# Softmax path of a fused encoder layer: chained minimum, splits behind exponentials and divisions, a dummy exponential

## The edit

In `shift_b` the second piece's minimum starts from the first piece's result, so the separate two-operand minimum (80 small instructions and the wait before each) is gone. In each unit's last gap, every weight split beyond the first row of that gap now stands behind the unit's two exponentials on ScalarE, and behind its divisions on GpSimd; with `gap_rows` as it is this concerns the split at row 8 and the one at row 12 of each pair. At the first row of each pair ScalarE runs an exponential of one spare column. A wait on `k_zeroed` orders the first gate projection behind the memset of the spare columns.

```diff
--- before.py
+++ after.py
@@ -208,6 +208,11 @@
     return 4 if 0 <= s < len(OUT_FILL) and OUT_FILL[s] else 0
 
 
+def softmax_gap(u, b):
+
+    return u >= 0 and b == len(gaps(u)) - 1
+
+
 def norm_cuts(u):
 
     g, t = unit(u)[2], unit(u)[1]
@@ -366,6 +371,7 @@
     gate_ring = [raw[:, 1 + 2 * (i // 2), 256 * (i % 2):256 * (i % 2) + 256] for i in range(GATE_SLOTS)]
     keysT = [of_room(9732, 1280), of_room(6948, 1600)]
     vals = [of_room(11012, 1280).rearrange("p (b d) -> p b d", d=P), of_room(10756, 1664).rearrange("p (b d) -> p b d", d=P)]
+    spare = of_room(13956, 2)
     pT = [[raw[:, 2, :]] * 2, [raw[:, 3, :], of_room(13444, 512)]]
     wide = raw[:, 1:3, :].rearrange("p a b -> p (a b)")
     p_rows = [[[of_room(12292 + 264 * (2 * s + h), 264) for h in range(2)] for s in range(2)],
@@ -972,6 +978,8 @@
             if c == 0:
                 if zi == 0:
                     act.wait_ge(kt_stored.sem, kt_stored.at(16 * KT_STORES))
+                if zi == 1:
+                    act.wait_ge(k_zeroed.sem, k_zeroed.at(1))
                 if zi == 2:
                     act.wait_ge(kv_stored.sem, kv_stored.at(16 * KV_STORES))
                 if zi % 2 == 1 and pair:
@@ -1043,18 +1051,24 @@
                     gate_load_next(KT * (body + 1) + 2 * step - 2)
                     gate_load_next(KT * (body + 1) + 2 * step - 1)
                 ends = []
-                for j in gap_rows(u, b):
+                late = softmax_gap(u, b)
+                for i, j in enumerate(gap_rows(u, b)):
+                    if i == 1 and late:
+                        exp(u, 0)
+                        exp(u, 1)
                     if j % WCH == 0:
                         f = 2 * WCH * (body + 1) + j // WCH
                         if f + 1 < CHUNKS:
                             hi_qg(f + 1)
                         else:
                             hi_out(0)
+                    if j == 0 and body >= 0:
+                        act.activation(spare[:, 1:2], spare[:, 0:1], ACT.Exp)
                     if body == -1 and j % 2 == 1:
                         gate_load_next(j // 2)
                     if j % KT == KT - 1:
                         ends.append(2 * body + 2 + j // KT)
-                if u >= 0 and b == len(gaps(u)) - 1:
+                if late and len(gap_rows(u, b)) == 1:
                     exp(u, 0)
                     exp(u, 1)
                 for zi in ends:
@@ -1187,20 +1201,26 @@
             pa = p_rows[pair // 8][u % 2][h][0:r, cut[0]:cut[1]]
             pool.tensor_scalar(pa, pa, stat[0:r, u % 8, 1, h:h + 1], 1.0, ALU.mult, ALU.mult).then_inc(normed.sem, 1)
 
+        def unit_norms(u):
+            for cut in norm_cuts(u):
+                norm(u, 0, cut)
+                norm(u, 1, cut)
+
         lo_qg(0)
         for u in range(-STEPS, LAST_BODY):
             for b in range(len(gaps(u))):
-                for j in gap_rows(u, b):
+                late = softmax_gap(u, b)
+                for i, j in enumerate(gap_rows(u, b)):
+                    if i == 1 and late:
+                        unit_norms(u)
                     if j % WCH == 0:
                         f = 2 * WCH * (u // STEPS + 1) + j // WCH
                         if f + 1 < CHUNKS:
                             lo_qg(f + 1)
                         else:
                             lo_out(0)
-                if u >= 0 and b == len(gaps(u)) - 1:
-                    for cut in norm_cuts(u):
-                        norm(u, 0, cut)
-                        norm(u, 1, cut)
+                if late and len(gap_rows(u, b)) == 1:
+                    unit_norms(u)
         for step in range(len(OUT_FILL)):
             u = STEPS * (PAIRS - 1) + step
             for s in range(4):
@@ -1291,6 +1311,7 @@
         ins.then_inc(dve_chain.sem, 1)
         dve.wait_ge(dve_chain.sem, chained())
 
+        dve.memset(spare, 0.0)
         dve.memset(keysT[0][:, 1216:1280], 0.0).then_inc(k_zeroed.sem, 1)
 
         def topk_round(t):
@@ -1390,18 +1411,14 @@
                 if last:
                     dve.wait_ge(near_added.sem, near_added.at(2 * (u - 8 * STEPS) + h + 1))
                     dve.sem_inc(waits_apart.sem, 1)
-                to = 2 if len(cuts) == 1 else c
-                done = max_ready if len(cuts) == 1 else max_piece
+
+                to, done = (2, max_ready) if last else (0, max_piece)
                 dve.tensor_tensor_reduce(p_rows[1][u % 2][h][0:r, a:b], bank(3 + h)[0:r, 0:b - a], mk,
-                                         1.0, 3e38, ALU.add, ALU.min, st[:, to, h:h + 1]).then_inc(done.sem, 1)
-                if len(cuts) == 2:
-                    maxes[0] += 1
-                if len(cuts) == 2 and last:
-                    dve.wait_ge(max_piece.sem, max_piece.at(maxes[0]))
-                    dve.tensor_tensor(st[:, 2, h:h + 1], st[:, 0, h:h + 1], st[:, 1, h:h + 1], ALU.min).then_inc(max_ready.sem, 1)
-            if len(cuts) == 1:
+                                         1.0, st[:, 0, h:h + 1] if c else 3e38, ALU.add, ALU.min, st[:, to, h:h + 1]).then_inc(done.sem, 1)
+            if last:
                 dve.wait_ge(max_ready.sem, max_ready.at(2 * u + 2))
             else:
+                maxes[0] += 2
                 dve.wait_ge(max_piece.sem, max_piece.at(maxes[0]))
             dve.sem_inc(s_read.sem, 1)
```

## The computation

```python
mod = einsum(silu(c), w_ada) + b_ada; shift, scale, gate = split(mod, 3)
h = x * (1 + scale) + shift
qa, ka, va, ga, qb, kb, vb, gb, qi, ki, wi = split(h @ w_in)
# group A, 16 heads: keys of the own chunk and the two before it
s = qa @ ka.T / 8 + bias_a; p = exp(s - m); oa = (p / (sum(p) + exp(sink - m))) @ va
# group B, 16 heads: the 256 best keys of relu(qi @ ki.T) * wi
s = where(chosen, qb @ kb.T / 8 + bias_b, -inf); ob = softmax(s) @ vb
y = concat(oa * silu(ga), ob * silu(gb)) @ w_out
x = layer_norm(2 ** 0.25 * x + gate * y) * ln_g + ln_b
```

## Where the time went without the edit

| | |
|---|---|
| median of 3 executions | 2032.38 us (2032.35 to 2035.6) |
| the profiled execution: time, span | 2033.05 us, 2031.2 us |
| TensorE (PE) busy | 1918.9 us, 94% of the span |
| VectorE (DVE), ScalarE (ACT), GpSimd (POOL) busy | 988.2, 703.6, 616.1 us |
| mean granted clock of TensorE | 0.979 |
| span from 1000 to 1400 us (within group B): PE busy | 385.37 us |
| ACT_TABLE_LOAD at the exponential, L995 | 16 times, 20.5 us |
| DVE second minimum, L1401 | 80 times, 22.9 us, 286 ns each |

### Profiler output for the unedited kernel

The page is one execution under the profiler, slowest core; times in us unless marked ns, Lnnn a source line. Parts: engine busy times, 40 slices in busy tenths (PEclk is TensorE's granted clock), DMA queues, the critical chain, the costliest instruction groups (busy, mean ns, idle before and its releaser), DMA issues.

```text
span 2031.2 us, 34302 instructions
## 1 busy us (share of the span) xinstructions
PE 1918.9 (94%) x13047; PEld 1578.1 (78%) x13047; DVE 988.2 (49%) x2439; ACT 703.6 (35%) x1526; POOL 616.1 (30%) x678
## 2 busy tenths in 40 slices
PE   6889999999999999999999999999999889999994
PEld 3467779888888888888787887878877568887873
DVE  2443348856777788863333333333334432255237
ACT  2234342123333334333343443434435532221221
POOL 0331112122223222322232332333323334455442
PEclk8799999999999999999999999999999999999997
DMA  9954112332333233322211111111114135565554
GB/s 344 362 204 121 32 27 79 97 74 71 81 81 82 63 85 80 82 54 60 59 38 32 43 22 43 38 32 43 22 43 178 45 99 141 144 165 156 168 135 121
DMA packets 251267, 195.43 MB, mean 96 GB/s; under 512 B 149968, under 2 KB 203472, under 8 KB 249312
## 3 DMA queue, kind: packets, MB, share of 16 engines
q1 hardware_dynamic: 216560, 160.26, 28.5%
q10 hardware_dynamic: 33472, 28.75, 4.6%
q0 software_dynamic: 1072, 4.24, 0.6%
HBM read 172.86 MB, written 24.53 MB: 97 GB/s over the span
## 4 chain that ended last, share of the span: by engine, by line
PE 79%; DVE 5%; DMA 5%; ACT 4%; POOL 3%; issue 2%; SPq 2%; ACTq 0%; POOLq 0%; DVEq 0%
PE psum L1705 12%; PE psum L1707 11%; PE psum L1706 11%; PE psum L1765 6%; PE psum L1741 5%; PE psum L1785 5%; PE psum L1809 5%; PE psum L1810 4%; PE psum L1811 4%; PE psum L1632 3%; PE psum L1634 3%; PE psum L1633 3%; DMA w_raw<-in_w_out_dram 2%; DMA ada_ring<-in_w_ada_dram 2%; PE psum L1676 2%
## 5 line engine op out<-in xcount | busy, mean ns | idle before, releaser
L1705 PE MATMUL psum<-h_hi,w_hi 128*128 128x364 f32 (+1 forms) x1536 | 521.7, 340 | 5.3 <-issue 3.6
L1707 PE MATMUL psum<-h_lo,w_hi 128*128 128x364 f32 (+1 forms) x1536 | 504.1, 328 | 0.0
L1706 PE MATMUL psum<-h_hi,w_lo 128*128 128x364 f32 (+1 forms) x1536 | 502.0, 327 | 0.0
L1174 POOL TENSOR_TENSOR w_lo<-w_raw,w_hi 128x512 fp32r<-128x512 f32 x128 | 165.3, 1292 | 658.1 <-ACT w_hi L958 658.1
L1705 PEld LDWEIGHTS psum<-h_hi,w_hi 128*128 128x128 f32 x1536 | 289.2, 188 | 14.4 <-issue 11.1
L1706 PEld LDWEIGHTS psum<-h_hi,w_lo 128*128 128x128 f32 x1536 | 289.9, 189 | 0.0
L1707 PEld LDWEIGHTS psum<-h_lo,w_hi 128*128 128x128 f32 x1536 | 288.6, 188 | 0.0
L1010 ACT ACTIVATE w_raw<-psum 128x512 f32<-128x512 f32 (+1 forms) x176 | 96.0, 545 | 468.1 <-PE psum L1765 468.0
L1180 POOL TENSOR_TENSOR w_lo<-w_raw,w_hi 128x512 fp32r<-128x512 f32 x120 | 169.1, 1410 | 200.7 <-ACT w_hi L966 200.7
L1188 POOL TENSOR_SCALAR room<-room 128x256 f32<-128x256 f32 (+7 forms) x305 | 160.4, 533 | 208.2 <-DVE room L1411 207.6
L1809 PE MATMUL psum<-w_hi,h_hi 128*128 128x512 f32 x474 | 192.0, 405 | 9.7 <-POOL w_lo L1180 5.2
(11 more groups left out here) (178 smaller groups left out, 2811.6 us busy)
## 6 DMA issues: line engine op xcount, KB each, us to landing
w_raw<-in_w_out_dram SPq DMA_DIRECT2D x268, 128.0 KB, 3.0
ada_ring<-in_w_ada_dram SPq DMA_DIRECT2D x64, 512.0 KB, 9.3
w_raw<-in_w_in_dram SPq DMA_DIRECT2D x256, 128.0 KB, 2.5
w_raw<-in_w_ada_dram ACTq DMA_DIRECT2D x124, 128.0 KB, 2.2
x_rows<-in_x_prompt_dram SPq DMA_DIRECT2D x8, 1024.0 KB, 12.6
w_raw<-in_w_in_dram SPq DMA_DIRECT2D x32, 256.0 KB, 2.9
room<-in_x_prompt_dram SPq DMA_DIRECT2D x32, 256.0 KB, 5.9
mix_transposed<-room SPq DMA_DIRECT2D x14, 544.0 KB, 3.5
```

What stands on the lines that cost most here:

```text
L1174: pool.tensor_tensor(wlo[:, f % SPLIT, :], raw[:, 0, :], whi[:, f % SPLIT, :].bitcast(F32), ALU.subtract).then_inc(lo_ready.sem, 1)
L1705: pe.matmul(Z, w_hi, hh[:, k, a:b], start=(k == 0), stop=False)
L1706: pe.matmul(Z, w_lo, hh[:, k, a:b], start=False, stop=False)
L1707: ins = pe.matmul(Z, w_hi, hl[:, k, a:b], start=False, stop=(k == KT - 1))
```

## Forecast, written ahead of the run

TensorE, busy 94% of the span, bounds the kernel. Seven pairs times (0.75 + 1.15 + 0.9) = 19.6 us, plus about 2 us in the last pair, less 3 us: 18.5 us less, 2014 us, range 2008 to 2022.

## Measured

Run time went down by 1.1%.

| kernel | median us | lowest to highest |
|---|---|---|
| before, 4 executions | 2032.37 | 2031.58 to 2035.6 |
| after, 4 executions | 2011.72 | 2008.12 to 2014.54 |

The kernel after is faster: ratio 0.9894, 95% interval 0.9872 to 0.9917, 20.65 us between the medians (by the interval, 16.9 to 26.0 us). The prediction said 2014 us and a range of 2008 to 2022. The profiled execution of after took 2014.14 us, with a span of 2012.4 us; PE is busy 1920.7 us, nearly as much as before (1918.9), so the time comes from TensorE's waits.

A forecast was written before the change was run, and what follows sets the result against it.

The forecast's parts named there:

- the last pair: Scores waiting 6.5 us for VectorE to empty their banks: up to half should go, about 2 us.
- the first step: Each full pair of group B: transposes wait 0.75 us behind the exponential's 1.28 us table load; the dummy removes this.
- step 5: Full pairs of group B: without the 1.15 us one-column minimum, exponentials start about 1.15 us earlier; some 0.1 us wait stays.
- Steps 3 and 4: Full pairs of group B: splits at rows 8 and 12 hold exponentials and divisions, 1.1 us a pair; 0.9 expected back.
- group A gains nothing: In group A the transposes have no such waits, so no gain was expected there.
- The reserve: 3 us taken off the forecast gain for waits that pass to another releaser.
- The way to slower: Splits behind divisions reach TensorE 1.29 us late, two places in 16 pairs: 41 us lost, about 2052 us; slower chance 0.02.

## Looking back

### Why the prediction was right, and the last pair wrong

**The main cause.** The kernel got 20.65 us faster because TensorE, the bounding engine, no longer waits for the softmax of group B. In the seven full pairs of group B TensorE's transposes of the probabilities waited for GpSimd's divisions four times a pair, 0.75 us in the first step, 0.77 in step 3, 0.36 in step 4 and 1.26 in step 5 (the first of the seven pairs lacks the 0.75); of 21.9 us of such waits in the whole kernel 1.5 us are left, and the stage of these pairs, from ScalarE's table load for Silu after pair 7 to the one after pair 14, went from 587.91 to 565.90 us, 22.0 us less. In the last six of these pairs the four waits were all the idle time that the profile lists for TensorE, 3.15 us a pair, and 0.15 us of it is left. Each part alone, put into the kernel before, shortened this stage by: the dummy exponential 5.3 us, the chained minimum 8.0 us, the moved splits 9.3 us. The sum is 22.6 us, against 22.0 us for all together, so the parts act on different waits and nearly add up; in the last six pairs the period, the time from one such load to the next, fell by 0.8, 1.1 and 1.3 us for one part each and by 3.2 us for all. On the whole time the parts measured 3.1, 6.7 and 7.5 us less, each within 2 to 3 us.

**The first step: the dummy hides a table load.** The prediction said that the table load ahead of the first step's exponential costs 0.75 us a pair, seven times; with the dummy alone the period fell from 84.0 to 83.2 us in six pairs, and the first of the seven had no such wait to lose. ScalarE in the kernel before:

```profile
1303.51 0.27 ACT L1012 ACTIVATE w_raw<-psum 64x128 f32<-64x128 f32 x1 [1.54 <-PE psum L1765]
1303.80 1.28 ACT L995 ACT_TABLE_LOAD   x1
1305.10 0.40 ACT L995 ACTIVATE room<-room 128x128 f32<-128x128 f32 x1
```

The load of 1.28 us stood between a copy that ended at 1303.78 us and the exponential at 1305.10 us. With the dummy it runs ahead of that copy, where ScalarE had been idle for 1.54 us; load and dummy take 1.49 us, so they only just fit. It is the idle place that makes this free, not the number of loads: there are as many as before. The Trainium skill, in "ScalarE: Activation LUTs", section "What ACT_TABLE_LOAD costs", gives 1283 ns for the load, as the trace does, and about 2.66 us in all with a drain; here the exponential started 1.30 us after the load did, and no such drain shows.

**Step 5: the minimum was held by another engine.** The prediction said that without the one-column minimum 1.15 us a pair come back; with the chained minimum alone the period fell by 1.1 us and the wait from 1.26 to 0.15 us. The minimum lasted 1.15 us and ended as GpSimd's split of weights ended. With the minimum kept and only that split moved behind the divisions, the minimum took 0.16 us and the wait fell to 0.28 us (0.60 us in two of the seven pairs). So of the 1.15 us about 1.0 was GpSimd's split, and 0.16 the operation. The Trainium skill, in "SBUF — State Buffer", section "Who interferes with whom", says that a VectorE instruction with two inputs in SBUF contends with a GpSimd instruction that reads SBUF, the second to issue being held until the first is done, and that one with at most one SBUF input, outside the two-port modes, does not. The trace agrees: the separate minimum had two SBUF inputs, started 0.16 us after the split and ended with it. The chained one reads one tensor in PSUM and one in SBUF (and its start column in SBUF), and ran its 0.75 us in the middle of a split of 1.30 us, no longer than beside no split (0.74 us).

**Steps 3 and 4: the splits.** The prediction laid the other 1.1 us of waits a pair to the weight splits at rows 8 and 12, which stand ahead of the exponentials and divisions of steps 3 and 4, and counted on 0.9 of it, 6.3 us in seven pairs. The cause was right and the size too small: with the splits alone moved, both waits went, the stage was 9.3 us shorter and group A 1.0 us. In step 3 before, the minima were ready at 1318.82 us and the exponential began at 1321.08, behind a high split that waited for TensorE; on GpSimd the division waited another 0.45 us behind the low split; which of the two orders cost more was not tested. The listed waits were 1.13 us a pair, the period fell by 1.28 us, and the extra lies at the same two places. In pair 10, from the Silu load ahead of it to the transposes of step 3, it took 25.50 us before and 24.66 us with the splits moved, 0.84 us less for a wait listed as 0.78, and at step 4 another 0.43 us went for 0.36. Without the wait the transposes start 0.07 us before the recorded end of the matmul ahead of them (1156.84 and 1156.91 us), so a wait that goes wholly gives back a little more than its row says. In the first pair the stage gained 1.6 us, 0.3 of it from a wait for ScalarE that varies between executions.

That group A gains nothing was also slightly off: it had two such waits, 0.28 and 0.36 us, one in each of its last two pairs. With the splits moved its last pair was 0.5 us shorter and its first six about 0.1 us each.

**The step that failed: the last pair.** The prediction expected about 2 us in the last pair, from 6.5 us in which the scores of a unit wait for VectorE to leave their banks. With the chained minimum alone this wait was 6.4 us. With the whole change it was 4.8 us, but with the dummy alone, which leaves the minimum as it was, 4.3 us, so this is not the minimum's doing. The time from the first output product to the end was 471.84 us before and 471.35 after; with the chained minimum alone it was 469.85 us, with the splits alone, which leave the minimum as it was, 470.29 us. The wait was read wrongly: in all five places it is that of a unit's second piece of scores for the release of the first piece's banks, and no minimum of one column follows a first piece. The place of one of them in the kernel before, timeline, all engines:

```profile
1584.61 2.64 DVE L1426 TENSOR_TENSOR h_lo<-h_lo_plain,h_hi 128x1088 fp32r<-128x1088 f32 x2 [0.84 <-ACT h_hi L1070]
...
1587.18 0.28 DVE L1395 CUSTOM_DVE_ANT_0 room<-psum,room 128x128 f32<-128x128 f32 x1
...
1587.38 0.28 DVE L1395 CUSTOM_DVE_ANT_0 w_raw<-psum,room 128x128 f32<-128x128 f32 x1
...
1587.79 0.70 PE L1741 MATMUL psum<-room 64*128 64x512 f32 x2 [1.36 <-DVEq L1406]
```

VectorE was busy for 2.64 us with low parts of the mixed rows for the output projection, took the two heads' first pieces after that, and 0.13 us after the second the scores began. Three of the other four stand behind the same 2.6 to 2.7 us of low parts, the last behind 1.29 us.

**The reserve that wasn't needed.** The prediction took off 3 us for waits that pass to another releaser. In the last six full pairs none did, since the four waits were the only ones there and each had its own cause. The forecast of 18.5 us had 2 us too much for the last pair, 3 us too little for the splits and 3 us of reserve that was not called on; put right, these give 22.5 us, about what the stage (22.0 us) and group A (1.1 us) gained. That the time came out at 20.65 us, nearer to the forecast, is in part luck: the medians are of four executions each and the interval is 16.9 to 26.0 us, and the two profiled executions are only 18.8 us apart because the one of the kernel after reached its first scores 4.6 us later, in a stretch where other executions differ as much.

**The way to slower did not come.** It was that the splits behind the divisions would reach TensorE late, 1.29 us in two places of each pair. No new wait for weights arose in the pairs: the periods fell to 80.8 us evenly (81.1 in the first of the seven pairs), and a chunk's weights are needed only four rows after its split.

### What to carry to other kernels

When the bounding engine repeats the same small waits every period, take each by its place and follow it back on its own: the reorder of two in-order queues, one hidden table load and one removed instruction each gave their share, and the shares added up. Look at what stands ahead of the short operation on the critical chain in its engine's program order, a split that waits for another engine above all. Before a wait is counted as won, check which instruction releases it: in the last pair the scores did wait for VectorE, but for its reading of the first piece, and 2.64 us of other work stood ahead of that.

### What the runs showed of the hardware

A one-column operation of VectorE, 0.16 us alone, took 1.15 us beside a GpSimd instruction of 1.29 us, in step 5 of six pairs (0.83 us in one more) and 0.69 us in step 6; of 80 of them 14 took over 0.2 us, one in step 5 and one in step 6 of each full pair of group B. Both end as GpSimd's instruction ends: at 1344.61 and 1344.59 us in step 5, at 1357.02 and 1357.01 us in step 6.

Starting the minimum from a column instead of a constant has a price. The groups of VectorE's instructions on 128x512, kernel before (busy us, mean ns):

```profile
L1395 DVE CUSTOM_DVE_ANT_0 room<-psum,room 128x512 f32<-128x512 f32 x72 | 48.7, 685 | 6.9 <-PE psum L1741 6.6 <-DVE psum L1387 0.2
```

and after:

```profile
L1416 DVE CUSTOM_DVE_ANT_0 room<-psum,room 128x512 f32<-128x512 f32 x72 | 50.4, 724 | 6.6 <-PE psum L1758 6.6
```

The group mixes instructions that start from a constant with those that start from a column. One by one, in a full pair of group B, those from a column took 0.74 to 0.75 us and those from a constant 0.68 to 0.69 us: some 0.06 us each, against 0.16 us and a wait for the removed minimum.
